# The output projection with unsplit fp32 operands, a last tile in two ring banks, and roots on ScalarE

## The diff under test

The output projection multiplies fp32 operands as they are, so a product is one matmul and not three, and nothing is split. `w_out` is loaded in four parts of 1 MB, and z and x for all four tiles in one transfer each, ahead of use. Two output buffers alternate and are stored by halves. The gated half has two buffers; silu(z) of all tiles is computed in slot 30. The two roots (of the head norm from the second tile on, and of the post-norm) are a Sqrt on ScalarE and a reciprocal on VectorE, in place of a bit trick with three Newton steps on VectorE. The last tile accumulates in two banks of the ring, its conv half ahead of its gated half, and in slot 32 the order of steps is another. Tile 2's products move to the last slot.

```diff
-OUT_DUE = (0, 0, 0, 0, 0, 8, 16, 24, 24, 24, 36, 48)
+OUT_STEPS = 2 * KB
+OUT_PARTS = 4
+def out_due(k):
+    if k == 0:
+        return (0, 0, 0, 0, 0, 2, 4, 6, 8, 8, 10, 12)
+    if k == 1:
+        return tuple(OUT_STEPS - 4 + n for n in (1, 2, 3, 4, 4, 4, 6, 8, 10, 12, 14, 16))
+    return tuple(2 * OUT_STEPS - 4 + n for n in (1, 2, 3, 4, 4, 4, 4, 4, 4, 4, 4, 4))
...
+    if s == tiles:
+        return ["y0", "x00", "x01", "s0", "o0", "y1", "yT", "out0", "out1", "x10", "x11", "o1"]
...
+        def out_bank(u):
+            if u < OWN_TILES - 1:
+                return [acc[:, ct] for ct in range(2)]
+            return [ring[(f"out{ct}", tiles)][:] for ct in range(2)]
...
             def out_weights(n):
-                kb = OUT_ORDER[n]
-                if n >= 2:
-                    sp.wait_ge(*owlo_done(n - 2))
-                sp.dma_start(ost[:, n % 2], inp["w_out"][0, kb * P:(kb + 1) * P, :]).then_inc(ow_loaded[n % 2], 16)
+                kbs = OUT_ORDER[n * KB // OUT_PARTS:(n + 1) * KB // OUT_PARTS]
+                rows = inp["w_out"][0, kbs[0] * P:(kbs[-1] + 1) * P, :]
+                sp.dma_start(ow[:, kbs[0]:kbs[-1] + 1], rows.rearrange("(k p) d -> p k d", p=P)).then_inc(ow_loaded[n], 16)
...
             sp.wait_ge(pj_filled, blocks * NU)
+            for n in range(OUT_PARTS):
+                out_weights(n)
+                if n == 1:
+                    sp.dma_start(z[:], mix_dram[NP:].rearrange("u p t -> p u t")).then_inc(z_loaded, 16)
...
-                act.activation(owhi[:, OUT_ORDER[n]], ost[:, n % 2], ACT.Copy).then_inc(owhi_ready, 1)
...
+            def out_std(u):
+                act.wait_ge(sq_added, u + 1)
+                act.activation(oss[:, 2:3], oss[:, 2:3], ACT.Sqrt, scale=1.0 / D, bias=eps[:, 1:2]).then_inc(out_std_ready, 1)
+            def o_std(u):
+                act.wait_ge(sq_summed, u + 1)
+                act.activation(rn[:, 1], rn[:, 0], ACT.Sqrt, scale=1.0 / HD, bias=eps[:, 0:1]).then_inc(std_ready, 1)
...
-            def out_products(u):
...
-                    for ct in range(2):
-                        cs = slice(ct * 512, (ct + 1) * 512)
-                        for k, (y, w) in enumerate(((yhi, owhi), (yhi, owlo), (ylo, owhi))):
-                            last = pe.matmul(acc[:, ct], y, w[:, kb, cs], start=n == 0 and k == 0, stop=n == KB - 1 and k == 2)
...
+            def conv_products(u):
+                bank = out_bank(u)
...
+                for n in range(NP):
+                    kb = NP + n
...
+                    for ct in range(2):
+                        pe.matmul(bank[ct], yc[:, n, own_cols(u)], ow[:, kb, ct * 512:(ct + 1) * 512], start=n == 0, stop=False)
+                        yield
+            def gated_products(u):
+                bank = out_bank(u)
+                pe.wait_ge(y_ready, u + 1)
+                for first_kb in (0, 2):
...
+                    for ct in range(2):
+                        for kb in (first_kb, first_kb + 1):
+                            last = pe.matmul(bank[ct], yg[:, u % 2, kb], ow[:, kb, ct * 512:(ct + 1) * 512], start=False, stop=kb == NP - 1)
...
+                if s == last_slot:
+                    before = conv_products(OWN_TILES - 2)
+                    for _ in range(3):
+                        next(before)
+                    turn_o(s)
+                    for _ in before:
+                        pass
+                    for n in range(OWN_TILES - 2, OWN_TILES):
+                        for _ in gated_products(n):
+                            pass
```

More of the change, by code:

```diff
@@ L636 @@
 FILLS = len(FILL_SHARES)
-OUT_ORDER = list(range(NP, KB)) + list(range(NP))
-OUT_DUE = (0, 0, 0, 0, 0, 8, 16, 24, 24, 24, 36, 48)
+OUT_ORDER = [kb for kb in range(NP, KB)] + [kb for kb in range(NP)]
+OUT_STEPS = 2 * KB
[6 more added lines that the diff above has]
+    return tuple(2 * OUT_STEPS - 4 + n for n in (1, 2, 3, 4, 4, 4, 4, 4, 4, 4, 4, 4))
 def slot_steps(s, tiles, first_own):
@@ L653, in slot_steps, with state_phase @@
     return [name for name, there in steps if there]
-def state_phase(nc, shapes, inp, mix_dram, yc_dram, first, out, stored):
+def state_phase(nc, shapes, inp, mix_dram, yc_dram, first, out):
     cst, load_shapes = shapes
@@ L910, in _ @@
                 sp.dma_start(pg[:].rearrange("p c d -> p (c d)"), inp["post_g"][0:1, :].to_broadcast([P, D])).then_inc(pg_loaded, 16)
[L911 to L922, removed]
@@ L924, in _ @@
-            load_own(0)
-            for u in range(OWN_TILES):
[L926 to L930, removed]
+            sp.dma_start(xres[:].rearrange("p u c d -> p u (c d)"), inp["x_own"][HALO:].rearrange("(u p) d -> p u d", p=P)).then_inc(xres_loaded, 16)
+            for u in range(OWN_TILES):
+                for ct in range(2):
+                    if u == OWN_TILES - 1 and ct == 1:
+                        sp.wait_ge(last_ready, 1)
+                    else:
+                        sp.wait_ge(out_ready[ct], u + 1)
+                    sp.dma_start(out[own_cols(u), ct * 512:(ct + 1) * 512], ots[u % 2][:, ct]).then_inc(stored[u % 2], 16)
@@ L932, in _ @@
+            for b in range(2):
+                sp.wait_ge(stored[b], 16 * OWN_TILES)
         @block.scalar
@@ L990, in hook @@
                         keep_unit(m, unit)
-                    if s == split_slot and point < KB:
-                        split_out(point)
+                    if s == out_slot and point >= FILLS - OWN_TILES:
+                        silu_tanh(point - (FILLS - OWN_TILES))
                 if has_e:
@@ L1010, in slot @@
                 if 1 <= u < OWN_TILES:
+                    o_std(u)
+                if u == 2:
                     square_out(u - 1)
@@ L1066, in slot @@
                 hook(3)
+                if own_tile(c) and s == tiles:
+                    copy_out(0, s)
+                    out_std(u - 1)
                 if has_c:
@@ L1069, in slot @@
                     ring.drained(act.activation(Y[:, 1], ring.whole(("y1", s)), ACT.Copy), ("y1", s))
-                if own_tile(c):
+                if own_tile(c) and s < tiles:
                     copy_out(0, s)
+                if u == 1:
+                    square_out(u - 1)
+                    out_std(u - 1)
                 hook(4)
@@ L1082, in slot, with affine @@
                 hook(7)
[L1083 to L1087, removed]
+                def affine():
+                    ring.wait_filled(act, ("yT", s))
+                    if u >= 2:
+                        act.wait_ge(acc_filled, 2 * (u - 1))
+                    for p in range(NP):
+                        last = act.activation(yg[:, u % 2, p], ring.pairs(("yT", s))[:, p], ACT.Identity, scale=gn[:, 0, p:p + 1],
+                                              bias=gn[:, 1, p:p + 1])
+                    ring.drained(last, ("yT", s))
+                if s == tiles:
+                    affine()
                 if own_tile(c):
                     copy_out(1, s)
[L1090 to L1099, removed]
+                if 0 <= u < OWN_TILES and s != tiles:
+                    affine()
                 hook(8)
@@ L1148, in _ @@
                 slot(s)
-            square_out(OWN_TILES - 1)
+            for u in range(OWN_TILES - 2, OWN_TILES):
+                square_out(u)
+                out_std(u)
         @block.gpsimd
@@ L1174, in mix_unit, with add_x @@
                 pool.tensor_tensor(out[:, 0:1], carry[:, 1 - m % 2, o:o + 1], keep[:, b, 0:1], ADD).then_inc(mixed, 1)
+            def add_x(u):
+                pool.wait_ge(xres_loaded, 16)
+                for ct in range(1 if u == OWN_TILES - 1 else 2):
+                    pool.wait_ge(out_scaled, 2 * u + ct + 1)
+                    o = ots[u % 2][:, ct]
+                    pool.tensor_tensor(o, o, xres[:, u, ct], ADD).then_inc(out_ready[ct], 1)
             def low(m):
@@ L1191, in hook @@
                         mix_unit(m, unit)
[L1192 to L1198, removed]
-                            pool.tensor_tensor(owlo[:, kb], ost[:, 0], owhi[:, kb].bitcast(F32), SUB).then_inc(owlo_ready[0], 1)
+                    if s == out_slot and point >= FILLS - OWN_TILES:
+                        n = point - (FILLS - OWN_TILES)
+                        pool.wait_ge(tz_ready, n + 1)
+                        pool.tensor_tensor(sz[:, :, own_cols(n)], sz[:, :, own_cols(n)], z[:, :, own_cols(n)], MUL).then_inc(sz_ready, 1)
                 def form_BK():
@@ L1295, in slot @@
                 hook(11)
+                if 1 <= u < 3:
+                    add_x(u - 1)
             slot(first_slot)
@@ L1300, in _ @@
                 slot(s)
+            for u in range(OWN_TILES - 2, OWN_TILES):
+                add_x(u)
         @block.vector
@@ L1307, in _ @@
             v.memset(carry[:], 0.0)
+            v.memset(eps[:, 0:1], GN_EPS)
+            v.memset(eps[:, 1:2], RMS_EPS)
             def weights_low(kb):
@@ L1358, in scale_out @@
                 yield
```

(139 more changed lines are left out.)

115 lines of the change are left out of this document (43 added, 72 removed).

## The computation

```python
h = rmsnorm(x, pre_g)
p = h @ w_in
# group A, 8 heads x 64: a recurrence over all 4096 steps, then a norm for each head
o = wkv7_scan(r, decay, k, v, kk, a)
o = group_norm_heads(o, gn_g, gn_b)
o = o + sum(r * k * r_k) * v
y_rwkv = o * silu(z_r)
# group B, 512 channels: gated causal convolution, layer norm
y_conv = silu(c) * silu(z_c)
out = concatenate([y_rwkv, y_conv]) @ w_out        # 1024 x 1024
x = x + rmsnorm(out, post_g)                       # root over 1024 channels of a row
```

## Baseline

| what | value |
|---|---|
| time, median of 3 runs | 1456.93 us (1456.14 to 1470.36) |
| the profiled execution's own time | 1450.83 us |
| span of the profiled execution, slowest core | 1449.0 us |
| spans of the 8 cores | 1434.8 to 1449.0 us |
| TensorE matmul busy | 1235.5 us (85%) |
| VectorE busy | 897.6 us (62%) |
| ScalarE busy | 743.3 us (51%) |
| GpSimd busy | 663.1 us (46%) |
| granted TensorE clock, by core | 0.919 to 0.939 |
| TensorE busy, of 50 us at 1200 to 1250 us | 48.57 us, clock 1.00 |
| TensorE busy, of 50 us at 1250 to 1300 us | 33.47 us, clock 0.80 |
| TensorE busy, of 24 us at 1425 to 1449 us | 9.73 us, clock 0.74 |

### One profiled run, no edit

The page is one execution under the profiler, slowest core; times in us unless marked ns, Lnnn a source line. Parts: engine busy times, 40 slices in busy tenths (PEclk is TensorE's granted clock), DMA queues, the critical chain, the costliest instruction groups (busy, mean ns, idle before and its releaser), DMA issues.

```text
span 1449.0 us, 69228 instructions; the slowest of 8 cores (1434.8 to 1449.0 us)
## 1 busy us (share of the span) xinstructions
PE 1235.5 (85%) x31034; PEld 1121.3 (77%) x31034; DVE 897.6 (62%) x2052; ACT 743.3 (51%) x1704; POOL 663.1 (46%) x928
## 2 busy tenths in 40 slices
PE   4586673489999999999999999999999999948874
PEld 4586662489888888888888888888988889846763
DVE  2699974445665666666565766666675666565652
ACT  3222224366556666655666665566666555553221
POOL 1355642455455454645535364553545454354221
PEclk9798866678999999999999999999999999968987
DMA  7311141411011110101011010101101010022111
GB/s 159 90 58 59 59 138 68 118 60 62 4 62 33 33 62 5 62 4 62 31 34 36 30 62 4 62 18 48 57 9 62 4 63 33 4 76 81 39 38 51
DMA packets 47862, 73.82 MB, mean 51 GB/s; under 512 B 28976, under 2 KB 31920, under 8 KB 45520
## 3 DMA queue, kind: packets, MB, share of 16 engines
q1 hardware_dynamic: 47568, 69.40, 15.3%
HBM read 64.15 MB, written 5.24 MB: 48 GB/s over the span
## 4 chain that ended last, share of the span: by engine, by line
PE 55%; DVE 10%; ACT 8%; issue 4%; POOL 2%; DMA 1%; SPq 1%; POOLq 0%; ACTq 0%; DVEq 0%
PE b_acc L1648 25%; PE b_bank L1728 5%; PE b_bank L1712 5%; PE b_bank L1743 4%; DVE b_X_V L1513 4%; PE b_acc L1671 3%; PE b_bank L1790 2%; ACT b_xT L943 2%; PE b_bank L1814 2%; PE b_bank L1756 1%; PE b_bank L1828 1%; PE b_bank L1906 1%; PE b_bank L1847 1%; ACT b_k_mod L1021 1%; DVE b_S_sum L1509 1%
## 5 line engine op out<-in xcount | busy, mean ns | idle before, releaser
L1648 PE MATMUL b_acc<-b_x_hi,b_w_hi 128*128 128x256 f32 x1152 | 342.5, 297 | 42.2 <-POOL b_x_lo L1179 32.6
L1648 PE MATMUL b_acc<-b_x_hi,b_w_lo 128*128 128x256 f32 x1152 | 341.5, 296 | 0.7 <-issue 0.7
L1648 PE MATMUL b_acc<-b_x_lo,b_w_hi 128*128 128x256 f32 x1152 | 342.0, 297 | 0.0
L1648 PEld LDWEIGHTS b_acc<-b_x_hi,b_w_hi 128*128 128x128 f32 x1152 | 224.2, 195 | 48.8 <-POOL b_x_lo L1179 32.8
L1648 PEld LDWEIGHTS b_acc<-b_x_lo,b_w_hi 128*128 128x128 f32 x1152 | 224.6, 195 | 4.6
L1648 PEld LDWEIGHTS b_acc<-b_x_hi,b_w_lo 128*128 128x128 f32 x1152 | 224.0, 194 | 4.6
L950 ACT ACTIVATE b_keep<-b_raw,b_mu 128x256 f32<-128x256 f32 x144 | 73.2, 508 | 282.8 <-DVE b_raw L1339 281.6
L1172 POOL COPY b_carry<-b_raw 128x1 f32<-128x1 f32 x144 | 36.6, 254 | 292.5 <-ACT b_raw L951 292.1
L595 PE MATMUL a_pj<-a_x_hi,a_w_hi 128*128 128x272 f32 x320 | 103.5, 323 | 49.3 <-DVE a_raw L549 28.9
L1339 DVE TENSOR_TENSOR b_raw<-b_acc,b_rs 128x256 f32<-128x256 f32 x144 | 60.1, 418 | 124.0 <-PE b_acc L1648 118.7
L1237 POOL TENSOR_TENSOR b_k_mod<-b_k_mod,b_mix 128x512 f32<-128x512 f32 x32 | 40.8, 1274 | 169.2 <-DVE b_log_W L1490 166.0
(11 more groups left out here) (226 smaller groups left out, 3096.3 us busy)
## 6 DMA issues: line engine op xcount, KB each, us to landing
b_xT<-in_xT_seen SPq DMA_DIRECT2D x16, 1024.0 KB, 5.0
b_xT<-in_x_seen SPq DMA_DIRECT2D x16, 1024.0 KB, 5.1
a_w<-in_w_units SPq DMA_DIRECT2D x20, 512.0 KB, 4.3
b_ow<-in_w_out SPq DMA_DIRECT2D x8, 512.0 KB, 4.0
b_mix<-in_w_prefix SPq DMA_DIRECT2D x5, 576.0 KB, 11.4
a_xT<-in_xT_own SPq DMA_DIRECT2D x4, 544.0 KB, 9.5
a_x<-in_x_own SPq DMA_DIRECT2D x1, 2048.0 KB, 15.0
own_mix<-a_mix SPq DMA_DIRECT2D x8, 256.0 KB, 2.7
```

Source lines behind the costliest of these rows:

```text
L1648: last = pe.matmul(pj[g % 2], w[:, kb, cs], x[:, m % 2, kb], start=kb == 0 and n == 0, stop=kb == KB - 1 and n == 2)
```

## Expected

It took the kernel to be bound by one serial pass through its last four slots, not a busy engine. Terms of 22, 2 and 17 us sum to 41, taken as 36 for hidden waits: 1421 us, range 1404 to 1440.

## Timing with the edit

New time over old: 0.9721, so faster.

The kernel after takes 1419.76 us (median of 4 runs, 1413.62 to 1420.80), the kernel before on the same chip 1456.54 us (1453.16 to 1470.36). The ratio is 0.9721, with a 95% interval of 0.9653 to 0.9790: faster by 2.8%. (The ratio is estimated from all undisturbed runs and is not the quotient of the two medians, which would be 0.9748, or 2.5%.) The profiled execution took 1413.62 us, its span is 1411.8 us on core 4, and the spans of the eight cores are 1396.9 to 1411.8 us.

A forecast was written before the change was run, and what follows sets the result against it.

The forecast's parts named there:

- Slot 30 falls to 43 us, 22 us off: First of the last four slots: without the split and w_out's copies, 65.4 us falls nearly to 43 us, 22 us off.
- Slot 31, 2 us off because 48 products become 16: Second of the last four slots: 48 products at 0.35 us become 16 unsplit, 17 us becomes 11 to 16, partly hidden.
- Two stretches with z leave the path, about 21 us: Behind slot 31: z loaded whole and its gate computed early take two stretches off the chain, about 21 us.
- The bunched products give back 6 us: Last slots: 24 or more unsplit products at 0.85 to 1.0 us bunch up and cost some 6 us.
- The roots save 2 us at the end: End of the kernel: roots on ScalarE save 2 us.
- The forecast rival: Last slots: states and norms set them, seven roots add 2 us each, bunched products 1.2 us; 1474 us; slower-by-over-1% chance 0.02.

## Review

### Why the prediction was right, and where its steps were not

The predicted 1421 us (1404 to 1440) meets the measured 1419.76 us, and faster was right. That the sum met it so closely is luck. Its three terms were 22 us for slot 30, 2 us for slot 31 and 17 us behind it, 41 us in all, of which 5 us were taken off again for waits hidden behind these. Measured are 13.8, 1.6 and 21.5 us, 36.9 us in all: one term 8 us too large, one 4.5 us too small, and within the last one a step worth 21 us that brought 2.9 us. Slots 30 and 31 are the first two of the last four slots, in which the output projection is worked, and "behind slot 31" is slots 32 and 33 up to the end of the span; lengths of slots are medians of the eight cores in one profiled execution of each kernel.

**The main cause.** The time left because waits left, and with them the low clock, not because TensorE has less to do. Behind slot 31 TensorE is busy for 40.4 us of 59.3 us in the kernel before and for 39.9 us of 40.0 us in the kernel after; its granted clock there is 0.80 and 1.00. In slot 30 its busy time rose from 41.3 to 44.2 us (42.5 us with unsplit operands alone), while the slot grew shorter and VectorE, ScalarE and GpSimd had less to do. Of the 36.9 us by which the last four slots shrank, unsplit operands put alone into the kernel before (with `w_out` loaded in four parts) bring 18.0 us. Of these 11.4 us lie in slot 30, where the three engines no longer pass `w_out` through. On the slowest core of the kernel before, VectorE stood still for 10.9 us in that slot for high parts of `w_out` from ScalarE, and TensorE for 14.7 us for VectorE's steps of the recurrence; with unsplit operands alone the latter is 4.7 us on the same core (core 4). The other 6.5 us lie behind slot 31: the waits for the low part of y, 9.9 us on core 4, became waits of 3.7 us for the gate, and the products behind them ran at the full clock, 7.15 us for the eight unsplit ones against 8.2 and 8.5 us for the 24 split ones. The second pair of banks brings 6.8 us (with the last tile put back into the first pair, and tile 2's conv half in its place in slot 32, the stretch grew from 46.7 to 53.6 us), the roots on ScalarE 3.4 us there and 2.8 us in slot 31 (with them put back on VectorE). z loaded ahead brings 2.1 us when it is added to the unsplit kernel, but the cores of that kernel lie between 59.5 and 63.7 us behind slot 31, so this part is hardly clear of the scatter, and the whole times don't show it. If such parts add up, these four leave 2.7 us of the 21.5 us behind slot 31, by subtraction, for what was not run alone: the order of slot 32, two buffers for the gated half, and squares taken by halves.

**Slot 30 falls to 43 us, 22 us off.** Right in direction, mis-sized: it fell from 64.5 to 50.7 us, 13.8 us. I took the length of the next slot as the measure. But that slot has no next tile to prepare, and slot 30 is the first with all four stages at once. Moving the four gated products of tile 0 out of it took only 1.8 us off, so they are not what holds it. What does is not settled; on the slowest core of the kernel after the trace has TensorE at a granted clock of 0.75 in it, a gate waited for 3.1 us, and 4.2 us in two gaps before short matmuls, put down to nothing but issue. `w_out`, z and x, 7 MB together, come in there, at 304 GB/s from 1270 to 1290 us; no run shows whether that costs anything.

**Slot 31, 2 us off because 48 products become 16.** It fell by 1.6 us, but not for this reason: with unsplit operands alone it fell by 0.1 us, and with the roots back on VectorE it is 42.9 us, longer than before (41.7 us). The step took 0.35 us for each of the 48 from the last products of the kernel before, which run at a granted clock of 0.66; in slot 31 twelve of them take 3.1 us, 0.26 us each:

```profile
1373.34 3.08 PE b_acc L1671 x12
```

At that price the 48 are about 12 us and not 17 us, and 16 unsplit ones at 0.86 us are 13.8 us: dearer, not cheaper. The step also misread a row: its eight records of a median of 1061 ns were four matmuls, each shown as two. An unsplit product takes 0.86 us at the full clock, its three fp32r matmuls 0.70 us. The Trainium skill, in FP8 and Floating Point Precision, section TensorE Precision Notes, says that true fp32 takes four passes through the array. If a pass takes one column in each cycle of 2.4 GHz, which is my assumption, four passes of 512 columns are 0.853 us, an estimate; the 0.86 us of the trace agree with it.

**Two stretches with z leave the path, about 21 us.** This step failed. With z of tiles 1 to 3 loaded ahead, and nothing else, the stretch behind slot 31 fell by 2.9 us and the whole time by 0.25%, with an interval that takes in no change (0.9942 to 1.0007). The load stood in the chain because it came last, and others ended just before it: in slot 32 z landed at 1396.8 us and the tile's transposes ran at 1396.5 us. In the last slot the conv products waited for the one pair of banks, and the transposes stood behind them in TensorE's order. The 17 us that the prediction took off behind slot 31 were 21.5 us in fact, mostly from other parts: splits, clock, banks and roots.

**The bunched products give back 6 us.** They do set the end now: from 1378.6 to 1405.0 us TensorE does nothing but products, and four transposes among them. But in the kernel before TensorE had 40.4 us of work there too, much of it at the lower of its two clocks (granted 0.80 on average, 1.00 after), so the dearer products cost no time on balance.

**The roots save 2 us at the end.** The last root saves 1.8 us; with tile 2's it is 3.4 us, and 2.8 us more in slot 31. The forecast rival was that each root costs 2 us for handing over to ScalarE and setting it up, and that the kernel then ends at 1474 us (its seven roots would be 14 us of that; the other 3 us it did not work out). It is refuted by the run with the roots back on VectorE, whose last slots are 6.2 us longer. In the last four slots the trace has one `ACT_TABLE_LOAD`, 1283 ns at 1326.1 us, ahead of the first root, and none for the six behind it; every tanh and exponential of these slots lies before it. The Trainium skill, ScalarE: Activation LUTs, section Table sets: the hidden batching unit, has exp and tanh in one set and sqrt in another and advises to batch by set. The order of this kernel does so, and the trace agrees.

### What to carry to other kernels

A transfer that stands in the chain of waits is worth only its lead over the next thing that would have been waited for; look up when each other input of the same instruction was ready before you take its length off. At the end of a program ask whether the last tiles share one accumulator, and whether the order of the engine lets the next tile's independent half in while the first is normed and scaled. Splitting fp32 into three fp32r matmuls is cheaper for TensorE (0.70 against 0.86 us here), but where TensorE stands still anyway, the engines that split are the cost. Take the price of a matmul from rows at the clock of the stretch that you forecast: the same split product was 0.26 us a matmul in one slot and 0.35 us in another.

### What the runs showed of the hardware that was not expected

- The profile shows one fp32 matmul of 128x512 as two records, 0.43 us apart at the full clock; whoever counts records takes a product for half its price.
- A wait of 2.9 us of TensorE between two runs of eight products did not lower its clock (6.88 us for 16 records ahead, 7.13 and 6.88 us behind), while in slot 30 a wait of 3.1 us came with products at half the rate behind it (3.78 us for four records; granted clock 1.00 from 1300 to 1308.8 us, 0.50 from 1314.1 to 1322.6 us).
- The stretch up to the end of slot 29, in which no edit changes the work of an engine, took between 1265.2 and 1282.5 us in the medians of the profiled runs. These 17 us are nearly as much as the largest part measured here; only stretches behind it told the parts apart, and why it varies is open.
